# One score bank, two banks for turned probabilities, and probabilities scaled by ScalarE

### What is the reference?

```python
# forgetting attention, for each of 8 heads and each block of 128 queries
s = einsum('bhqd,bhkd->bhqk', qi, kt) * Dh ** -0.5      # Dh = 64
s = s + ci[..., None] - c[:, :, None, :]                # c = cumsum(log forget gate)
s = where(k_pos[None, :] <= q_pos[:, None], s, -inf)
o = einsum('bhqk,bhkd->bhqd', softmax(s, axis=-1), vt)
# memory cross-attention, 4 heads of 256
s = einsum('bshd,bnhd->bhsn', q, k) * 256 ** -0.5
o = einsum('bhsn,bnhd->bshd', softmax(s, axis=-1), v)
```

### What was edited?

In the forgetting attention all scores go to bank 0, so that the scores of unit k wait for the reduction of unit k-1 (`maxed`); before, they waited for the reader two places back. The transposed probabilities go to banks 1 and 2 in turn, and a transpose waits for the subtraction of two units before (`pt_l`), not one. The spread gates go to bank 3 (head 0 in bank 0), in another turn. In both attentions the scaling of the probabilities by the inverted sum is done by ScalarE, right behind the exponential of the next unit; VectorE still inverts the sum.

```diff
-        def s_bank(k):
-            return bank[fox_slot(k) % 2]
+        def fp_bank(k):
+            return bank[1 + k % 2]
+
+        def cum_bank(hd):
+            return bank[3 if hd else 0]
...
+            def normalise(u, w):                                      # ScalarE
+                r = slice(u % 4, u % 4 + 1)
+                act.wait_ge(rsum, u + 1)
+                act.activation(prob[:, u % PROBS, 0:w], prob[:, u % PROBS, 0:w], ACT.Copy,
+                               scale=rr[:, r]).then_inc(normed, 1)
...
                 for k in range(N_FOX + LATE + 2):
-                    if k < N_FOX - 1 and k % TC == TC - 1:
-                        cum_spread(k // TC + 1)
                     if k < N_FOX:
                         ...
                         act.activation(prob[:, k % PROBS, 0:w], prob[:, k % PROBS, 0:w], ACT.Exp,
                                        bias=nmx[:, r], scale=-1.0, accum_out=rs[:, r]).then_inc(expd, 1)
+                    if 0 < k <= N_FOX:
+                        normalise(k - 1, key_width(FOX_UNITS[k - 1][1]))
...
                         act.activation(pt_hi[:, 0:nk, i * P:(i + 1) * P],
-                                       bank[2][:, 0:nk * P].rearrange("p (j n) -> p j n", n=P),
+                                       fp_bank(k - LATE)[:, 0:nk * P].rearrange("p (j n) -> p j n", n=P),
                                        ACT.Copy).then_inc(pt_h, 1)
+                    if k % TC == 1 and k // TC + 1 < FOX_H:
+                        cum_spread(k // TC + 1)
...
+                    if 0 < k <= len(MEM_UNITS):                       # ScalarE, memory attention
+                        normalise(u - 1, NMEM)
...
-            def normalise(u, w):
+            def inverse_sum(u):                                       # VectorE
 
                 r = slice(u % 4, u % 4 + 1)
                 dve.wait_ge(expd, u + 1)
                 dve.reciprocal(rr[:, r], rs[:, r]).then_inc(rsum, 1)
-                dve.wait_ge(rsum, u + 1)
-                dve.tensor_scalar(prob[:, u % PROBS, 0:w], prob[:, u % PROBS, 0:w], rr[:, r], None,
-                                  ALU.mult).then_inc(normed, 1)
...
                 def scores(k):                                        # TensorE
                     hd, i = FOX_UNITS[k]
                     w = max(key_width(i), 2 * P)
-                    if i == TC - 1 and hd + 1 < FOX_H:
-                        fox_free(cum_slot(hd + 1))
-                        cum_rows(hd + 1)
-                    fox_free(fox_slot(k))
-                    dst, tok = s_bank(k)[:, 0:w], slice(i * P, (i + 1) * P)
+                    if k:
+                        pe.wait_ge(maxed, k)
+                    else:
+                        pe.wait_ge(cb_ready, 1)
+                    dst, tok = bank[0][:, 0:w], slice(i * P, (i + 1) * P)
...
                 def turn(k):
 
                     pe.wait_ge(normed, k + 1)
-                    if k:
-                        pe.wait_ge(pt_l, k)
+                    if k >= 2:
+                        pe.wait_ge(pt_l, k - 1)
                     for j in range(key_width(FOX_UNITS[k][1]) // P):
-                        last = pe.transpose(bank[2][:, j * P:(j + 1) * P], prob[:, k % PROBS, j * P:(j + 1) * P],
+                        last = pe.transpose(fp_bank(k)[:, j * P:(j + 1) * P], prob[:, k % PROBS, j * P:(j + 1) * P],
                                             ident[:, :])
...
+                    if hd + 2 < FOX_H:                                # in output, ahead of the value products
+                        pe.wait_ge(cb_ready, hd + 3)
...
                     if k < N_FOX:
                         scores(k)
+                    if k % TC == 1 and k // TC + 1 < FOX_H:
+                        if k // TC >= 2:
+                            pe.wait_ge(y_l, k // TC - 1)
+                        cum_rows(k // TC + 1)
                     fill(k)
                     output(k - LATE - 1)
```

More of the change, by code:

```diff
@@ L820, in cum_spread @@
                     act.wait_ge(maxed, TC * (hd - 1))
-                act.activation(cum_b[:, hd % 2, :], bank[cum_slot(hd) % 2][:, :], ACT.Copy).then_inc(cb_ready, 1)
+                act.activation(cum_b[:, hd % 2, :], cum_bank(hd)[:, :], ACT.Copy).then_inc(cb_ready, 1)
+            def normalise(u, w):
[3 more added lines that the diff above has]
+                               scale=rr[:, r]).then_inc(normed, 1)
             def fox_attention():
@@ L1154, in fox_attention @@
                             dve.wait_ge(pturned, k - PROBS + 1)
-                        dve.tensor_tensor_reduce(prob[:, k % PROBS, 0:w], s_bank(k)[:, 0:w],
+                        dve.tensor_tensor_reduce(prob[:, k % PROBS, 0:w], bank[0][:, 0:w],
                                                  cum_b[:, hd % 2, 0:w], -1.0, -NEG, ALU.add, ALU.min,
@@ L1158, in fox_attention @@
                     if 0 < k <= N_FOX:
-                        normalise(k - 1, key_width(FOX_UNITS[k - 1][1]))
+                        inverse_sum(k - 1)
                     if k == 0:
@@ L1203, in mem_attention @@
                     if 0 < k <= len(MEM_UNITS):
-                        normalise(u - 1, NMEM)
+                        inverse_sum(u - 1)
                     output(k - LATE - 1)
@@ L1666, in cum_rows @@
             def cum_rows(hd):
-                pe.matmul(bank[cum_slot(hd) % 2][:, :], sel[:, hd:hd + 1].to_broadcast([P, P]), cum_hl[:, :],
+                pe.matmul(cum_bank(hd)[:, :], sel[:, hd:hd + 1].to_broadcast([P, P]), cum_hl[:, :],
                           start=True, stop=True).then_inc(cb_done, 1)
             def fox_attention():
[L1673 to L1678, removed]
                 def scores(k):
```

### What does the profiler show before the change?

The page is one execution under the profiler, slowest core; times in us unless marked ns, Lnnn a source line. Parts: engine busy times, 40 slices in busy tenths (PEclk is TensorE's granted clock), DMA queues, the critical chain, the costliest instruction groups (busy, mean ns, idle before and its releaser), DMA issues.

```text
span 1179.2 us, 15228 instructions
## 1 busy us (share of the span) xinstructions
PE 1158.5 (98%) x5664; PEld 965.3 (82%) x5664; DVE 356.3 (30%) x718; ACT 451.7 (38%) x740; POOL 489.9 (42%) x223
## 2 busy tenths in 40 slices
PE   9999999999999999999999999999999999999998
PEld 7888888888888778787778988878888888888886
DVE  2221221320005274655554204744131131130003
ACT  6232232331215456455625534545433232232113
POOL 5344354354442633222314853425435435434441
PEclk9999999999999999999999999999999999999999
DMA  6332323323232222111213442213332323222233
GB/s 201 97 101 90 106 89 102 93 92 104 89 108 72 72 90 90 41 55 49 89 55 110 158 161 90 84 49 120 101 95 92 104 89 106 89 96 101 90 107 108
DMA packets 84989, 113.03 MB, mean 96 GB/s; under 512 B 8846, under 2 KB 53964, under 8 KB 84940
## 3 DMA queue, kind: packets, MB, share of 16 engines
q1 hardware_dynamic: 84848, 112.34, 29.5%
q10 hardware_dynamic: 92, 0.02, 0.0%
HBM read 110.24 MB, written 2.10 MB: 95 GB/s over the span
## 4 chain that ended last, share of the span: by engine, by line
PE 61%; issue 25%; POOL 11%; DVE 2%; DMA 0%; ACT 0%; POOLq 0%; SPq 0%; DVEq 0%
PE bank L1426 20%; PE bank L1427 20%; PE bank L1430 20%; POOL w_lo L578 10%; PE bank L1467 1%; DVE h L1063 1%; DMA raw<-in_ffn_w_gu 0%; POOL q_lo L616 0%; POOL q_hi L616 0%; DVE tmp L1052 0%; DVE bank L1052 0%; PE bank L1503 0%; ACT xh L648 0%; PE bank L1488 0%; PE bank L1445 0%
## 5 line engine op out<-in xcount | busy, mean ns | idle before, releaser
L578 POOL TENSOR_TENSOR w_lo<-raw,w_hi 128x1024 fp32r<-128x1024 f32 x200 | 478.8, 2404 | 666.8 <-ACT w_hi L634 666.0
L1426 PE MATMUL bank<-xh,w_hi 128*128 128x512 f32 (+1 forms) x912 | 349.7, 383 | 1.2 <-POOL w_lo L578 1.1
L1427 PE MATMUL bank<-xh,w_lo 128*128 128x512 f32 (+1 forms) x912 | 348.4, 382 | 0.0
L1430 PE MATMUL bank<-xl,w_hi 128*128 128x512 f32 (+1 forms) x912 | 348.3, 382 | 0.0
L634 ACT ACTIVATE w_hi<-raw 128x1024 fp32r<-128x1024 f32 x200 | 209.0, 1057 | 350.2 <-DMA raw<-in_ffn_w_down 167.5
L1426 PEld LDWEIGHTS bank<-xh,w_hi 128*128 128x128 f32 x912 | 171.5, 188 | 34.9 <-POOL w_lo L578 1.5
L1430 PEld LDWEIGHTS bank<-xl,w_hi 128*128 128x128 f32 x912 | 171.4, 188 | 33.2
L1427 PEld LDWEIGHTS bank<-xh,w_lo 128*128 128x128 f32 x912 | 171.6, 188 | 31.9
L1426 PE MATMUL bank<-w_hi,mid_hi 128*128 128x512 f32 x352 | 137.3, 390 | 0.0
L1427 PE MATMUL bank<-w_hi,mid_lo 128*128 128x512 f32 x352 | 137.0, 389 | 0.0
L1430 PE MATMUL bank<-w_lo,mid_hi 128*128 128x512 f32 x352 | 137.0, 389 | 0.0
(11 more groups left out here) (232 smaller groups left out, 1216.4 us busy)
## 6 DMA issues: line engine op xcount, KB each, us to landing
raw<-in_ffn_w_gu SPq DMA_DIRECT2D x176, 256.0 KB, 2.9
raw<-in_ffn_w_down SPq DMA_DIRECT2D x88, 256.0 KB, 2.8
raw<-in_mix_w_in SPq DMA_DIRECT2D x48, 256.0 KB, 2.8
raw<-in_mem_w_kv SPq DMA_DIRECT2D x32, 256.0 KB, 3.1
raw<-in_mem_w_o SPq DMA_DIRECT2D x24, 256.0 KB, 2.9
raw<-in_mix_w_out SPq DMA_DIRECT2D x16, 256.0 KB, 3.0
raw<-in_mem_w_q SPq DMA_DIRECT2D x16, 256.0 KB, 2.8
h<-in_x SPq DMA_DIRECT2D x4, 512.0 KB, 5.4
```

The source lines that it names most:

```text
L578: gp.tensor_tensor(w_lo[:, n % SLOTS, :], raw[:, n % SLOTS, :], w_hi[:, n % SLOTS, :].bitcast(F32), ALU.subtract).then_inc(lo_ready, 1)
L1426: pe.matmul(dst, w[0], x[0], start=start, stop=False, skip_group_check=loose)
L1427: pe.matmul(dst, w[1], x[0], start=False, stop=False, skip_group_check=loose)
L1430: return pe.matmul(dst, w[0], x[1], start=False, stop=stop, skip_group_check=loose)
```

### How long did it take before?

| | before |
|---|---|
| median time | 1181.19 us |
| profiled execution: time, span | 1180.96 us, 1179.2 us |
| TensorE busy, whole span | 1158.5 us (98%) |
| VectorE busy | 356.3 us (30%) |
| ScalarE busy | 451.7 us (38%) |
| GpSimd busy | 489.9 us (42%) |
| TensorE busy from 450 to 570 us | 116.2 of 120 us |
| TensorE busy from 715 to 782 us | 63.0 of 67 us |
| granted TensorE clock in both stretches | 1.00 |

### What happened to the run time?

The kernel needs nearly the same time, 0.48% more.

The changed kernel took 1186.47 us (median of 5 runs, 1186.00 to 1188.19) against 1180.98 us for the kernel before beside it. The ratio is 1.0048, with a 95% interval of 1.0037 to 1.0060: about 5.5 us slower.

A forecast was written before the change was run, and what follows sets the result against it. It took TensorE as nearly always busy in both attentions, so only its short waits could change: 1181.2 - 2.5 (waits before transposes) + 1.0 (late reductions), about 1179.7 us, range 1177.0 to 1183.5 us.

The forecast's parts named there:

- the waits before the transposes would go: Forgetting attention, TensorE: a second bank for turned probabilities removes most of 2.5 us waited in four places; 0.6 us more at value products.
- the single score bank would cost about 1 us: Forgetting attention: TensorE's next scores wait for the reduction just before; about 1 us in all for turns lacking margin.
- ScalarE would take the scaling for about 18 us: Forgetting attention: 32 scalings on ScalarE, about 18 us more, fit its waits of 23.2 and 36.1 us but delay the subtraction.
- taking the scaling off VectorE helps where extra work makes it late: VectorE loses the scaling, 0.42 us median, 2.11 us at worst, which helps where extra evacuations make it late.
- the memory attention shows no net change: Memory attention: no net change in time expected from the change.
- The way to the other side: Forgetting attention: serial ring through the reduction holds TensorE 0.3 us in about half of 32 units, 5 us; about 1183.5 us; slower 0.22.

### Why was the prediction wrong?

The forecast was 1179.7 us, at most 1183.5 us; the changed kernel took 1186.5 us. The main cause: with one score bank, TensorE may not start the scores of a unit (one head and block of 128 queries, 32 in all) before VectorE has reduced those of the unit before, and that reduction comes late. TensorE waited 8.3 us for it in seven places. The change removed 3.1 us of waits for VectorE's subtraction of the rounded part from the transposed probabilities; the difference, 5.2 us, is the growth of the profiled span.

Two things make the reduction late. In three turns VectorE has extra work between subtraction and reduction: it evacuates the filling projection or multiplies with the decays. The scores of these turns, units 12 to 14, waited 5.58 of the 8.3 us. And in every turn ScalarE's scaling now stands between the reduction and the evacuation on which the subtraction waits. With the banks alone changed and the scaling left on VectorE, TensorE waited 5.6 us for reductions; the scaling on ScalarE brings that to 8.3 us.

Moves of the work show it. With the extra work moved ahead of the subtraction, where VectorE idles, the changed kernel took 1180.3 us instead of 1186.5 us, and TensorE's waits for reductions fell from 8.3 to 2.7 us; the same move took the kernel before from 1181.2 to 1178.2 us. So 6.2 - 3.0 = 3.2 us of the loss go with the place of the extra work. With that move and the scaling back on VectorE the changed banks took 1178.1 us, as much as the old banks with the move: the other 2.2 us go with the scaling on ScalarE. These shares are steps along one path, so that they add up to the loss proves nothing more, and along another path they differ: the scaling alone, with the old banks, costs 3.8 us, and the banks alone 3.2 us (about 1.5 of them a dip of TensorE's clock in the profiled execution, which that of the changed kernel does not show). Either half alone makes this kernel slower; with the scaling on VectorE, the banks do so only while the extra work is late.

- That the waits before the transposes would go (2.5 us, and 0.6 us at the products with the values): right, none is left.
- That the single score bank would cost about 1 us, because "most turns have one or two filling products, which give more margin": this is the step that failed. It measured 8.3 us. The margin was read in one turn (0.2 us at 508 us) and taken as the narrow case. In the same trace the scores of units 12, 13 and 14 began 1.2, 1.0 and 2.4 us before the reduction they were now to wait for. With the banks alone changed, these three units waited 1.23, 0.66 and 2.59 us, nearly what the trace of before had said. The kind of turn that was read was undersized too: units 17, 25 and 29, with margins of 0.2 us before, waited 0.59, 0.78 and 0.95 us, 2.3 us in all. In their turns ScalarE has not only the scaling but also the rounding of a weight block (1.05 us) ahead of the evacuation.
- That ScalarE would take the scaling for about 18 us, and that it fits its idle time, so that it got no cost in the sum beyond that 1 us: right in size, 32 scalings of 0.55 us on average, 17.6 us, but the second step that failed. With the scaling alone moved and the banks as before, the kernel took 1184.9 us, 3.8 us more, since the subtraction's waits for the evacuation rose from 44.9 to 68.8 us and TensorE's waits for the subtraction from 3.1 to 6.8 us. The prediction named this delay, but the 1 us for late reductions was all that it charged.
- That taking the scaling off VectorE helps where extra work makes it late: it did not show. In those turns the subtraction waited 1.7 to 3.4 us for ScalarE, so VectorE's freed time became idle time, and the extra work still stood behind the subtraction. The worst scaling of 2.11 us, which was read for this, lies in the memory attention.
- That the memory attention shows no net change: right, 56.8 us from first to last transpose before and 56.6 us after.
- The way to the other side, a serial ring from reduction to reduction through ScalarE that holds about half of the units for 0.3 us each, 5 us in all: the direction was right, the form was not. Two thirds of the waiting fell on three units, and 25 of the 32 units were held by 0.04 us or not at all.

What stays open: with the scaling behind the evacuation the changed kernel with the extra work early took 1179.1 us, so 1.2 of the scaling's 2.2 us go with its place in the chain from reduction to reduction. Of the remaining 1.0 us it was seen that the transposes then wait 1.0 us for the scaling; whether another place gives that back was not tried, nor was the scaling on ScalarE with the old banks and the extra work early.

### What carries over to other kernels?

When a buffer goes from two to one, its writer must wait for the reader just before: go through the trace before the change unit by unit and subtract the end of that read from the start of the next write. Where the difference is negative, expect a wait of about that size; one turn does not show it. Here the three largest, 1.2, 1.0 and 2.4 us, became 1.23, 0.66 and 2.59 us with the banks alone. Work added to the chain in front of the read, as the scaling here, comes on top. An engine's extra work belongs where that engine idles anyway, not between two links that another engine waits for: moving it was worth 3.0 us to the kernel before, about as much as the whole change could have won (3.1 us of waits). And work moved to an engine with idle time still costs if it is put into a serial chain through that engine.

### What did the runs show of the hardware?

GpSimd held VectorE up. In the changed kernel the product with the decays, 128 x 1024 from two SBUF operands, took 2.62 us while GpSimd split a weight block from 497.16 to 499.51 us; 1.07 us of it lie behind that end. The like product in a turn without a split took 1.22 us. A scaling of 128 x 512 took 1.72 us in the kernel before, started within a split that began at 507.51 and took 2.40 us, and 0.49 us outside a split:

```profile
507.51 2.40 POOL L578 TENSOR_TENSOR w_lo<-raw,w_hi 128x1024 fp32r<-128x1024 f32 x1 [10.76 <-ACT w_hi L634]
...
508.47 1.72 DVE L1130 TENSOR_SCALAR prob<-prob,rr 128x512 f32<-128x512 f32 x1
```

The splits themselves kept to 2.35 to 2.41 us in the forgetting attention of both kernels. The product with the decays was as slow in the kernel before (2.64 us), so this is no part of the difference; but by an estimate, 2.62 - 1.22 = 1.4 of the 3.15 us that unit 14 waited come from it. The Trainium skill, GPSIMD Engine Reference, section 1, lists GpSimd's SBUF interfaces as shared with VectorE, with contention for VectorE instructions that have two SBUF inputs or run in a two-port mode; the time of the product, which has two SBUF inputs, agrees with it. Whether the scaling runs in a two-port mode no run here shows.

A wait can also cost clock. With the banks alone changed, TensorE was busy 1.41 of the 4 us from 496 to 500 us, and its granted clock fell behind that; the stretches of that kernel (busy us of each engine, granted clock, DMA):

```profile
496.00:500.00 4.00, 1.41 (x8) 1.08 (x7) 3.64 (x6) 0.69 (x3) 1.86 (x1) 0.91 0.00 0
500.00:503.00 3.00, 3.00 (x9) 2.51 (x9) 2.53 (x6) 1.12 (x3) 0.00 (x0) 0.55 0.00 0
503.00:506.00 3.00, 3.00 (x17) 2.62 (x16) 0.19 (x1) 0.47 (x2) 0.00 (x0) 1.00 0.12 20
```

At 0.55 it was mostly at the lower of its two levels, 1.2 instead of 2.4 GHz, and 512-column matmuls started 0.43 us apart instead of 0.23 us. Ten runs of this kernel fell into two groups, 1182.7 to 1183.2 us and 1184.2 to 1184.9 us; the profiled one, with the dip, is of the upper group. From the start of unit 14's scores to that of the same matmul behind the dip it took 3.44 us (499.33 to 502.77 us), and 1.91 us in the changed kernel's profile (500.98 to 502.89 us): the dip cost 1.5 us, about the distance of the groups. That it makes the two groups is likely, but no run of the lower group was profiled. In the changed kernel's profiled execution a wait of 3.15 us left the clock at 1.00; its five runs fall apart too, 1186.0 to 1186.5 us (the profiled one among them) and 1188.0 to 1188.2 us, and why was not seen. The Trainium skill, TensorE: Matmul & The Clock Gate, part 1, says that "the default state is throttled, and activity releases the throttle"; the fall behind a mostly idle stretch agrees.
